# An mLSTM and S5 encoder step: 1/rms applied to the results in PSUM, and a re-ordered attention stage with paired heads

**Profile.** One profiled execution on the slowest core, in us unless ns is written; L12 is line 12 of the kernel. 1 busy time (PEld: TensorE's weight loads), 2 busy tenths in 40 slices (PEclk: granted clock), 3 DMA queues, 4 the chain that ended last, 5 costly groups with the idle time before them and its releaser, 6 DMA issues.

```text
span 923.7 us, 12452 instructions; the slowest of 8 cores (910.8 to 923.7 us)
## 1 busy us (share of the span) xinstructions
PE 866.2 (94%) x4954; PEld 615.7 (67%) x4954; DVE 615.1 (67%) x754; ACT 516.3 (56%) x705; POOL 247.9 (27%) x340
## 2 busy tenths in 40 slices
PE   5899999999999979998899899999899999899995
PEld 5799989877777757674557666666565655555553
DVE  3653223433277598843987888898788888778875
ACT  5551413533463433434967578776766677766664
POOL 0004903693299799970010000000000000000001
PEclk9899999999999999999999899999999999999999
DMA  8752322233322476839799999999999999999992
GB/s 239 136 95 47 69 48 69 70 92 93 115 73 65 95 134 117 157 121 309 250 267 348 336 311 339 345 349 329 339 343 349 336 335 344 336 334 346 346 341 105
DMA packets 62908, 204.86 MB, mean 222 GB/s; under 512 B 17149, under 2 KB 19409, under 8 KB 48690
## 3 DMA queue, kind: packets, MB, share of 16 engines
q1 hardware_dynamic: 59878, 199.86, 70.6%
q0 software_dynamic: 800, 3.09, 1.2%
q10 hardware_dynamic: 2172, 1.12, 0.5%
HBM read 202.21 MB, written 1.83 MB: 221 GB/s over the span
## 4 chain that ended last, share of the span: by engine, by line
PE 70%; DMA 13%; DVE 10%; ACT 4%; issue 2%; POOL 0%; POOLq 0%; ACTq 0%; DVEq 0%
PE psum L1226 27%; PE psum L735 23%; DMA raw<-in_w_down 6%; PE psum L707 4%; PE psum L746 4%; DVE lo L1716 3%; DVE lo L1703 3%; DMA raw<-in_w_gate 3%; DMA c_old<-in_state_mlstm_c 2%; ACT hi L1283 2%; PE psum L759 2%; PE psum L1239 1%; PE psum L829 1%; PE psum L818 1%; PE psum L841 1%
## 5 line engine op out<-in xcount | busy, mean ns | idle before, releaser
L1716 DVE TENSOR_TENSOR lo<-raw,hi 128x1024 fp32r<-128x1024 f32 x320 | 358.9, 1167 | 78.7 <-ACT hi L1283 77.8
L1283 ACT ACTIVATE hi<-raw 128x1024 fp32r<-128x1024 f32 x320 | 306.9, 1009 | 126.4 <-PE psum L1226 65.4
L1703 DVE SCALAR_TENSOR_TENSOR lo<-raw,g_col,hi 128x512 fp32r<-128x512 f32 (+1 forms) x96 | 108.3, 1171 | 104.5 <-ACT hi L1267 59.0
L1226 PE MATMUL psum<-hi,ht_hi 128*80 128x512 f32 x352 | 140.5, 399 | 8.8 <-ACT sg L1661 4.8
L735 PE MATMUL psum<-hi,xt_hi 128*128 128x512 f32 x320 | 134.5, 420 | 8.3 <-DVE lo L1703 8.3
L1226 PE MATMUL psum<-lo,ht_hi 128*80 128x512 f32 x352 | 139.1, 395 | 0.0
L1226 PE MATMUL psum<-hi,ht_lo 128*80 128x512 f32 x352 | 138.7, 394 | 0.0
L735 PE MATMUL psum<-lo,xt_hi 128*128 128x512 f32 x320 | 129.4, 404 | 0.0
L735 PE MATMUL psum<-hi,xt_lo 128*128 128x512 f32 x320 | 129.3, 404 | 0.0
L2323 POOL TENSOR_TENSOR xres<-xres,mix 80x512 f32<-80x512 f32 x3 | 4.2, 1406 | 396.4 <-DVE mix L2135 396.4
L735 PEld LDWEIGHTS psum<-hi,xt_hi 128*128 128x128 f32 x320 | 76.6, 239 | 22.5 <-issue 6.6
(11 more groups left out here) (398 smaller groups left out, 1164.2 us busy)
## 6 DMA issues: line engine op xcount, KB each, us to landing
raw<-in_w_down SPq DMA_DIRECT2D x44, 1024.0 KB, 32.4
raw<-in_w_in SPq DMA_DIRECT2D x64, 512.0 KB, 5.6
raw<-in_w_gate SPq DMA_DIRECT2D x32, 1024.0 KB, 26.7
raw<-in_w_up SPq DMA_DIRECT2D x32, 1024.0 KB, 28.6
raw<-in_w_out SPq DMA_DIRECT2D x16, 1024.0 KB, 19.4
raw<-in_w_gate SPq DMA_DIRECT2D x16, 768.0 KB, 26.0
raw<-in_w_up SPq DMA_DIRECT2D x16, 768.0 KB, 25.0
xrow<-in_x_rows SPq DMA_DIRECT2D x4, 1024.0 KB, 11.5
```

The lines of the kernel that those rows point to most:

```text
L1226: m = pe.matmul(psum[0:TO, bank + c, :], rows[rp], w[wp][:, 512 * c:512 * (c + 1)], start=(k == 0 and wp == 0 and rp == 0 and (stage != "d ...
L1283: act.activation(hi_of(n)[:, half], raw_of(n)[:, half], ACT.Copy).then_inc(hi_ready, 1)
L1703: m = dve.scalar_tensor_tensor(out=lo_of(n)[:, cols], in0=raw_of(n)[:, cols], scalar=g_col[:, k:k + 1], in1=hi_of(n)[:, cols].bitcast(F32) ...
L1716: dve.tensor_tensor(lo_of(n)[:, half], raw_of(n)[:, half], hi_of(n)[:, half].bitcast(F32), ALU.subtract).then_inc(lo_ready, 1)
```

**Old kernel.**

| what | value |
|---|---|
| time, median of 3 runs | 927.06 us (925.84 to 927.47) |
| profiled execution: its time / span of the slowest core | 925.54 us / 923.7 us |
| spans of the cores | 910.8 to 923.7 us |
| TensorE busy / VectorE / ScalarE / GpSimd | 94% / 67% / 56% / 27% |
| DMA traffic | 204.86 MB, mean 222 GB/s |
| stretch 100 to 150 us: TensorE busy, DMA share | 50.00 us, 0.28 |
| stretch 480 to 923 us: TensorE busy, DMA share, GB/s | 414.71 us, 0.96, 327 |

**Reference program.**

```python
hm = rmsnorm(x, g_pre_mix)                # x / rms(x) * g, over 2048 features
proj = hm @ w_in                          # q, k, v, output gate, input and forget gates, u
qk = silu(causal_conv(proj[..., :1024]))  # width 4
# mLSTM, 4 heads of 256 values and 128 keys:
s = (q @ k.T) * exp(dmat - m_t)
num = s @ v + g_inter * (c0 @ q);  den = sum(s) + g_inter * (n0 @ q)
h = num / max(|den|, exp(-m_t))
out_a = rmsnorm(h) * g_mh * sigmoid(og)
# S5, 64 groups: complex diagonal scan over u
z = gelu(C @ states + d_skip * u);  out_b = z * sigmoid(z @ w_glu + b_glu)
x = x + rmsnorm(concat(out_a, out_b) @ w_out)
x = x + rmsnorm((silu(hf @ w_gate) * (hf @ w_up)) @ w_down)   # hf = rmsnorm(x), 5632 wide
```

**Change tried.** Two parts. (1) x comes in four blocks of 512 features, each holding all 512 rows, and rows of step 4 are turned together; a block is turned by `pe.transpose`, without 1/rms, most of them between the tiles of units 0 to 2. The sums of squares are made later, and 1/rms is applied as a scale when results of w_in leave PSUM (as a column for rows of time, as a row for the gates, which are added to the bias afterwards). Only the 16 stream rows keep the diagonal. (2) In the attention stage odd heads go to the other 64 partitions of PSUM and the two heads of a pair are issued in turn; the S5 outputs move ahead of the stream's scores, the old C is loaded during the value units, the output gates' sigmoids come first on ScalarE, in smaller pieces, and the first unit's split, gelu and the split of z move up.

```diff
@@ turning x (TensorE)
-            def transpose_rows(t):
-                pe.wait_ge(diag_ready, t + 1)
...
-                            m = pe.matmul(psum[:, 4 * (t % 2) + q, P * k:P * k + n], xrow[t][:, P * c:P * (c + 1)],
-                                          diag[:, t, :], start=True, stop=True)
+            def turn_rows_of_x(q, t):
...
+                for k in range(4):
+                    m = pe.transpose(psum[:, x_bank(q, t), P * k:P * (k + 1)],
+                                     xrow[:, t, P * (4 * q + k):P * (4 * q + k + 1)], ident[:])
+                m.then_inc(tr_done, 1)
...
             for t in range(PT):
-                transpose_rows(t)
+                turn_rows_of_x(0, t)
...
+                if n < 4 and i == 0:
+                    pe.wait_ge(tr_lo, TURN_INDEX[n, t] + 1)
...
-                        if (n, i, t) == (0, 0, 1):
-                            transpose_rows(PT)
+                        for x in TURNS.get((n, i, t), ()):
+                            turn_rows_of_x(*x)
+                        if (n, i, t) == (2, 1, 1):
+                            turn_scales()
+                        elif (n, i, t) == (3, 0, 1):
+                            spread_scales()
@@ where the turned blocks are issued
+TURNS = {(n, i, 1): [(n + 1, 2 * i), (n + 1, 2 * i + 1)] for n in range(3) for i in range(2)}
+TURNS[0, 1, 1].insert(0, (0, PT))
@@ scales (TensorE)
+            def turn_scales():
+                pe.wait_ge(diag_ready, 2)
+                pe.wait_ge(chan_ready, 2)
+                for q in range(PT):
+                    m = pe.matmul(psum[0:1, 1, P * q:P * (q + 1)], stat[:, 3, q:q + 1], ident[:],
+                                  start=True, stop=True)
+                m.then_inc(rows_turned, 1)
+            def spread_scales():
+                pe.wait_ge(s5_state_in, 1)
+                pe.matmul(psum[0:36, 1, :], sel[0:1, 0, 0:36], r_row[:, 0:SEQ], start=True, stop=True
+                          ).then_inc(rows_turned, 1)
@@ leaving PSUM (ScalarE), one of five such places
-                                   ACT.Copy).then_inc(v_stored, 1)
+                                   ACT.Copy, scale=rcol[:, t:t + 1] if t < PT else 1.0).then_inc(v_stored, 1)
@@ attention (TensorE)
             key_scores()
+            s5_outputs()
             stream_scores()
-            pe.wait_ge(pt_ready, 2)
-            pe.wait_ge(dt_ready, 2)
-            for h in range(H):
-                for t in range(PT):
-                    pe.matmul(psum[0:OWN, 2 + h, 0:VA1], pt[:, t, h, :], va[:, t, h, :],
-                              start=(t == 0), stop=(t == PT - 1))
             pe.wait_ge(c0_loaded, 16)
...
+            pe.wait_ge(pt_ready, 1)
+            pe.wait_ge(dt_ready, 1)
+            for pair in range(H // 2):
+                for t in range(PT):
+                    for b in range(2):
+                        h = 2 * pair + b
+                        pe.matmul(psum[OWN * b:OWN * (b + 1), 2 + h, 0:VA1], pt[:, t, h, :], va[:, t, h, :],
+                                  start=(t == 0), stop=(t == PT - 1))
...
+                    for h in (2 * pair, 2 * pair + 1):
+                        out = psum[0:DSEQ, 2 + h, 0:VA1] if h % 2 else psum[OWN:TO, 2 + h, 0:VA1]
@@ attention (ScalarE)
             act.wait_ge(unit_done, U_GLU)
-            act.dma_start(c0_old[:], a["state_mlstm_c"][0, 0].rearrange("h (v p) d -> p (h v) d", v=2)
-                          ).then_inc(c0_loaded, 16)
+            for c in range(2):
+                act.activation(og[0:TO, 2 * c, :], psum[0:TO, 6 + c, 0:DV], ACT.Sigmoid, scale=rcol[0:TO, PT + 1:])
...
```

More of the change, by code:

```diff
@@ L139 @@
 RQ = T - TQ
+TURNS = {(n, i, 1): [(n + 1, 2 * i), (n + 1, 2 * i + 1)] for n in range(3) for i in range(2)}
+TURNS[0, 1, 1].insert(0, (0, PT))
+TURN_INDEX = {x: i for i, x in enumerate([(0, t) for t in range(PT)] + [x for xs in TURNS.values() for x in xs])}
 FFN_ORDER = [("gate", 0), ("up", 0), ("gate", 1), ("up", 1), ("down", 0), ("gate", 2), ("up", 2), ("down", 1),
@@ L280, in build @@
     va = at("va", [P, TT, H, VA1], M + 53 * KB)
-    xrow = [at(f"xrow{t}", [P, D], M + 8 * KB * t) for t in range(TT)]
-    diag = at("diag", [P, TT, P], M + 40 * KB)
-    junk = [at(f"junk{s}", [P, D], RING + 8 * KB * (RAW1 + s)) for s in range(2)]
+    xrow = at("xrow", [P, PT, D], M)
+    xrow_s = at("xrow_s", [DSEQ, D], M + 32 * KB)
+    diag = at("diag", [DSEQ, DSEQ], M + 40 * KB)
+    junk_act = at("junk_act", [P, 4, T], XT + 12 * T * 4)
+    junk_dve = at("junk_dve", [P, 4, T], XT + 33 * KB + 12 * T * 4)
+    r_row = at("r_row", [1, T], M + 10 * KB)
     g_rows = at("g_rows", [KT, P], M + 90.5 * KB)
@@ L569, in own_join @@
             return eng.tensor_tensor(now[:, 1], now[:, 1], tmp[:, 1], ALU.add)
[L571 to L577, removed]
         s5_c = {0: a["s5_c_re"], 1: a["s5_c_im"]}
@@ L618, in small @@
                 sp.dma_start(dst, src).then_inc(small_loaded, 16)
[L620 to L623, removed]
+            for q in range(4):
+                cols = slice(512 * q, 512 * (q + 1))
+                sp.dma_start(xrow[:, :, cols], x_rows[0:SEQ, cols].rearrange("(m t) d -> m t d", t=PT)
+                             ).then_inc(rows_loaded[q], 16)
+                if q < RAW1:
+                    load(q)
+                if q == 0:
+                    sp.dma_start(xrow_s[:], x_rows[SEQ:T, :]).then_inc(rows_loaded[PT], 16)
             small(rows_in[R_CONV:R_CONV + CONV, :], a["w_conv"][0])
@@ L678, in parts_of @@
                 return hi_of(n), lo_of(n)
-            def transpose_rows(t):
-                pe.wait_ge(diag_ready, t + 1)
[L683 to L689, removed]
-                            m = pe.matmul(psum[:, 4 * (t % 2) + q, P * k:P * k + n], xrow[t][:, P * c:P * (c + 1)],
-                                          diag[:, t, :], start=True, stop=True)
[L692 to L698, removed]
+            def turn_rows_of_x(q, t):
+                index = TURN_INDEX[q, t]
+                if t == PT:
+                    pe.wait_ge(diag_ready, 1)
+                    pe.wait_ge(tr_lo, TURN_INDEX[0, 2] + 1)
+                    for c in range(KT):
+                        for b in range(2):
+                            m = pe.matmul(psum[64 * b:64 * b + 64, 1, DSEQ * c:DSEQ * (c + 1)],
+                                          xrow_s[:, P * c + 64 * b:P * c + 64 * b + 64], diag[:],
+                                          start=True, stop=True)
+                    m.then_inc(tr_done, 1)
+                    return
+                if t == 0 or q and t == 2:
+                    pe.wait_ge(rows_loaded[q], 16)
+                if q:
+                    pe.wait_ge(tr_lo, (TURN_INDEX[q, t - 2] if t >= 2 else TURN_INDEX[q - 1, t + 2 if q > 1 else t]) + 1)
+                if q == 3 and t == 0:
+                    pe.wait_ge(cdiag_ready, 2)
+                for k in range(4):
+                    m = pe.transpose(psum[:, x_bank(q, t), P * k:P * (k + 1)],
+                                     xrow[:, t, P * (4 * q + k):P * (4 * q + k + 1)], ident[:])
+                m.then_inc(tr_done, 1)
             def row_unit(n, out, rows, cols, k0, first, last):
@@ L782, in turn_lambdas @@
                 pe.wait_ge(dis_dve, 2)
-                pe.wait_ge(chan_ready, 2)
+                pe.wait_ge(chan_ready, 3)
+                for t in range(PT):
+                    pe.matmul(psum[:, 1, 330 + t:331 + t], r_row[:, P * t:P * (t + 1)], ident[0:1, 0:1],
+                              start=True, stop=True)
+                for i, first in enumerate((TQ, T0)):
+                    pe.matmul(psum[0:T - first, 1, 334 + i:335 + i], r_row[:, first:T], ident[0:1, 0:1],
+                              start=True, stop=True)
                 for r in range(4):
@@ L1003, in key_exponents @@
                 for t in range(PT):
-                    m = pe.transpose(psum[:, 3, H * t:H * (t + 1)], r_b[:, P * t:P * (t + 1)], ident[0:H, 0:H])
-                m.then_inc(arg_done, 1)
+                    pe.transpose(psum[:, 3, 304 + H * t:304 + H * (t + 1)], r_b[:, P * t:P * (t + 1)],
+                                 ident[0:H, 0:H])
+                pe.matmul(psum[0:TO, 3, 320:320 + H], r_m[:, T0:T], ident[0:H, 0:H], start=True, stop=True)
+                pe.matmul(psum[OWN:P, 3, 324:324 + H], r_m[:, own], ident[0:H, 0:H], start=True, stop=True)
+                pe.matmul(psum[0:DSEQ, 3, 324:324 + H], r_m[:, stream], ident[0:H, 0:H],
+                          start=True, stop=True).then_inc(arg_done, 1)
             def key_scores():
@@ L1035, in stream_scores @@
                 for h in range(H):
[L1036 to L1039, removed]
+                    m = pe.matmul(psum[:, 1, 448 + DSEQ * h:448 + DSEQ * (h + 1)], sel[:, h, :], r_g[:, stream],
+                                  start=True, stop=True)
+                m.then_inc(arg_done, 1)
             def s5_outputs():
                 pe.wait_ge(own_states, 1)
-                pe.wait_ge(em_ready, 1)
```

(152 more changed lines are left out.)

96 lines of the change are left out of this document (32 added, 64 removed).

**After the run.** The edit hardly moved the run time (+0.43%).

The changed kernel is slower: 931.20 us median of 6 runs, beside 926.64 us for the kernel before; the ratio is 1.0043, interval 1.0028 to 1.0058, so 4.0 us are lost by the ratio where 15 us were forecast as gain. Measured again unedited, beside new measurements of the kernel before, it took 930.11 us and the other 925.60 us, ratio 1.0042 (1.0025 to 1.0058). The profiled execution spans 914.1 to 929.1 us over the cores (before: 910.8 to 923.7), mean 921.9 against 918.1 us. Ratios, and gains or losses said to be by the ratio, leave out executions that a lower clock of one die made longer, so they can differ by about 1 us from the differences of the medians; of the profile of the attention part alone only the six cores at full clock are read.

The account below looks back on a forecast made before the run. TensorE was taken as the bound up to about 410 us, the weight stream behind it; 927 less 9 us at the start and 6 us in attention gave 912 us, range 903 to 921 us.

Parts of the forecast that it names:

- The start gives 9 us: Before and around the first unit: less idle and cheaper turning of x, minus added scale work, net 9 us saved.
- First unit at 12.5 us, 10 us idle, 4.4 us saved: Kernel start: the first unit needs only a quarter of the features and half a weight unit, so TensorE idles less.
- 64 transpositions save 7.6 us, the scales add 3: Turning x: 0.137 us a block instead of 0.256, 7.6 us saved; turned and spread scales cost 3 us.
- The attention stage gives 6 us: Attention: overlapping paired heads save about 6 us, other work starts earlier; unused DMA time bounds what passes to 6 us.
- What TensorE saves or loses at the start passes to the end: Up to about 410 us TensorE bounds the kernel, the weight stream behind it, so start savings should reach the end.
- The strongest way to the other side: TensorE waits at the later groups for ScalarE and VectorE, 930 us: Units' turning waits at twelve groups, sigmoid pieces delay exponents: both gains gone, 3 us added, 930 us; slower's chance 0.06.

**Why the prediction was wrong.**

The forecast was 912 us, the change measured 931.2 us beside 926.6 us. The main cause: TensorE now asks for data before it has landed. On core 6 its first unit began at 14.5 us in place of 29.8, and it came to the small tensors at 55.2 us in place of 61.8, while the last of them landed at 60.6 us (57.9 in the kernel before). It waited 5.4 us for that tensor and 4.6 us for the S5 output matrices, which had to leave PSUM before the fourth block of x could be turned, and its clock fell around these waits. With these requests moved behind unit 2, the turning of the S5 diagonal (the lambdas) and the gates inside unit 3, the splits on ScalarE and VectorE moved to match, and the same loads in the same order, the kernel took 922.7 us beside 930.1 us for the changed kernel and 925.6 us for the one before on the same chip.

- "The start gives 9 us": this step failed. The start part alone made the kernel slower by a ratio of 1.0097, 9.0 us (medians 936.6 and 928.8 us). The estimate looked at the wait before the first unit and took everything behind it as a row of matmuls that follows without gaps. TensorE's busy time in the first 80 us fell from 66.7 to 57.7 us in the mean over the cores, and the end of unit 31 came 9.2 us later.
- "First unit at 12.5 us, 10 us idle, 4.4 us saved": half right. It started at 14.5 us on core 6, after 10.6 us of waits where the kernel before has 12.9 on that core; then the second block of x, 2 KB a run and behind a weight unit in the queue, cost another 2.7 us of waiting inside unit 0. So nothing was saved here. Reading x in 8 KB runs, tried in a reordered kernel, did not help either: the waits for x fell from 9.6 to 5.9 us on one core, others grew, and the end of unit 31 moved by 0.5 us.
- "64 transpositions save 7.6 us, the scales add 3": mis-sized. The turning fell from 16.5 to 12.0 us, 4.5 us and not 7.6. The price of 0.137 us a block had been read from a row of eight in the attention stage, at a granted clock of 1.00, and it held for three such rows here: 1.03 to 1.09 us. Right behind the waits of 4.6 and 2.7 us eight took 1.94 and 1.97 us, and the first sixteen, behind one of 5.3 us, 3.65, so half of the blocks paid nearly double. The scales took 1.0 + 1.0 + 1.0 + 0.4 us, 3.4 beside the estimated 3. But the S5 matrices' turning beside the waits rose from 2.1 to 3.7 us and the small rows' from 0.7 to 1.0. TensorE's work in these groups thus did not shrink at all: 4.5 us less against 5.3 more. The Trainium skill, page "Perfetto Trace Analysis", section "Transposes", has logical transposes done as a transpose and not as a standard matmul; the fall from 16.5 to 12.0 us goes the same way.
- Not looked at: the splits of x. Now written with a step of 4 floats, a high part takes 1059 ns in the mean on ScalarE where it took 604, and a low part, for which VectorE also reads the high part in that step, takes 1030 ns where it took 680 (both with one smaller form among 13 after); TensorE waited 2.0 us for them. The Trainium skill, page "SBUF — State Buffer", section "Door 1: The DMA port swizzle", says that SBUF has cache lines of 16 bytes and that each access which crosses to a new line pays. With this step every element crosses, and the longer means of this trace agree with that, though no run changed the step alone.
- "The attention stage gives 6 us": right for the stage within the whole change, with its mechanism; in the kernel's time it never showed alone. The values of the four heads went from 8.7 to 3.9 us, the stage from 54.6 to 47.6 us, and the unused DMA time between 450 and 460 us from 4.7 to 1.0 us in the mean over the cores. With the attention part alone in the kernel before, the stage took 51.9 us and the kernel gained only 2.3 us by the ratio. A wait of 2.6 to 4.9 us for which the profile names no releaser is of the size of what is missing; its cause is open.
- "What TensorE saves or loses at the start passes to the end": right, and it hurt. The weight stream behind attention starts when unit 31 is done, and that came 9.2 us later, of which the shorter stage gives 7.0 back and leaves 2.3 us at its end. The loss by the ratio was 4.0 us; 1.4 us more came up behind the stage in the mean over the cores, for a reason that is not known.
- "The strongest way to the other side: TensorE waits at the later groups for ScalarE and VectorE, 930 us": that is nearly the time that came, but slower had too small a chance, 0.06, and the agreement is in part luck, since this way gave up both gains. The large waits were not for the splits at each of twelve groups; they were two, for a small tensor's DMA and for ScalarE's order, and the attention gain stayed.

What stays: even with the order mended, the end of unit 31 comes at 411.8 us, 2.6 us later than in the kernel before, and its stage takes 47.9 us in place of 54.6: 4.1 us sooner at the end of the stage, beside 4.0 us gained by the ratio. So this gain is of the size of attention's, and the start part shows none of its own in any run. That attention gives 4.0 us here and 2.3 us put in alone is within what the intervals of the two ratios allow (0.9937 to 0.9977, 0.9962 to 0.9987) or goes with the unexplained wait; no run tells which.

**What to carry to other kernels.**

When a change lets an engine start earlier, list what that engine asks for next and when each of these lands now: a transfer that lands just ahead of its use becomes a wait as soon as the use moves up by more than that lead. In the kernel before, the small tensors landed at 57.9 us and TensorE wanted them at 61.8 us, so no wait for them stood in its profile; with the use 6.6 us sooner the wait was 5.4 us. Move the request with the engine's work or move the load, and look at the in-order helper engines between the load and the use, since they pass the delay on to what stands behind it.

**What was not expected of the hardware.**

- Idle stretches cost more than their own length: around the waits of 5.4 and 4.6 us the granted clock of core 6 was 0.94, 0.72 and 0.83 in three stretches of 10 us, where the reordered kernel, which does not stand idle there, had 1.00. Turning the S5 matrices took 3.7 us there and 2.1 us in the kernel before.
- Long runs for 12,800 small packets, the same bytes, took the wait for the gate columns away, yet in the kernel before they cost 0.2% (1.0021), and the reordered kernel took 924.1 against 922.7 us with them and with x in 8 KB runs.
- Two halves of the array's columns worked side by side on separate heads: 32 records of 257 columns took 3.9 us where one after the other they took 8.7.
- A chip with a mean granted clock of 0.90 took 949.7 us for the kernel before, where another at 0.98 took 926; only kernels of the same chip can be compared.
